# FFN1's first group unit by unit, and the next groups' weight sums in portions

**Profile.** The page is one execution under the profiler, slowest core; times in us unless marked ns, Lnnn a source line. Parts: engine busy times, 40 slices in busy tenths (PEclk is TensorE's granted clock), DMA queues, the critical chain, the costliest instruction groups (busy, mean ns, idle before and its releaser), DMA issues.

```text
span 784.0 us, 11912 instructions; the slowest of 8 cores (779.3 to 784.0 us)
## 1 busy us (share of the span) xinstructions
PE 755.8 (96%) x4426; PEld 688.0 (88%) x4426; DVE 645.3 (82%) x898; ACT 403.6 (51%) x637; POOL 325.9 (42%) x224
## 2 busy tenths in 40 slices
PE   7997899999999999999999999999999999899996
PEld 5787799999999999999999998989877776688885
DVE  3894869897979797979797779699558889999996
ACT  3543254434343434353435355552355668788885
POOL 0259287959595959595959610200001210000000
PEclk8999699999999999999999999999999999999999
DMA  8337313041313131313132367594139888899991
GB/s 242 111 95 198 110 30 133 28 135 33 130 40 122 45 119 50 113 49 114 53 110 63 127 197 250 201 288 140 50 99 315 288 276 278 281 302 323 313 322 67
DMA packets 42513, 122.29 MB, mean 156 GB/s; under 512 B 3800, under 2 KB 5976, under 8 KB 42200
## 3 DMA queue, kind: packets, MB, share of 16 engines
q1 hardware_dynamic: 39120, 111.95, 44.4%
q10 hardware_dynamic: 3336, 9.59, 4.1%
HBM read 121.00 MB, written 3.15 MB: 158 GB/s over the span
## 4 chain that ended last, share of the span: by engine, by line
PE 73%; DVE 10%; issue 3%; DMA 3%; ACT 3%; POOL 1%; ACTq 0%; DVEq 0%
PE ps L661 23%; PE ps L663 23%; PE ps L662 23%; DVE w_lo L484 5%; PE ps L835 2%; DMA w_raw<-weights 2%; ACT w_hi L1122 1%; DMA bias<-bias_rows 1%; POOL f_lo L548 1%; DVE probs L1834 1%; DVE vals L1821 0%; DVE hid_lo L558 0%; POOL bias L632 0%; PE ps L1080 0%; DVE x L1701 0%
## 5 line engine op out<-in xcount | busy, mean ns | idle before, releaser
L661 PE MATMUL ps<-s_hi,f_hi 128*128 128x320 f32 x560 | 174.2, 311 | 5.1 <-DVE up_value L1612 5.1
L662 PE MATMUL ps<-s_lo,f_hi 128*128 128x320 f32 x560 | 173.6, 310 | 0.0
L663 PE MATMUL ps<-s_hi,f_lo 128*128 128x320 f32 x560 | 173.6, 310 | 0.0
L548 POOL TENSOR_TENSOR f_lo<-w_raw,f_hi 128x512 fp32r<-128x512 f32 x84 | 121.5, 1461 | 22.5 <-ACT f_hi L1131 22.4
L661 PE MATMUL ps<-hid_hi,f_hi 128*128 128x320 f32 x352 | 110.8, 315 | 3.6 <-DVE hid_lo L558 3.5
L661 PEld LDWEIGHTS ps<-s_hi,f_hi 128*128 128x128 f32 x560 | 105.7, 189 | 5.9 <-DVE up_value L1612 5.6
L662 PE MATMUL ps<-hid_lo,f_hi 128*128 128x320 f32 x352 | 109.8, 312 | 0.0
L663 PE MATMUL ps<-hid_hi,f_lo 128*128 128x320 f32 x352 | 109.8, 312 | 0.0
L662 PEld LDWEIGHTS ps<-s_lo,f_hi 128*128 128x128 f32 x560 | 105.7, 189 | 0.1
L663 PEld LDWEIGHTS ps<-s_hi,f_lo 128*128 128x128 f32 x560 | 105.7, 189 | 0.0
L484 DVE TENSOR_TENSOR w_lo<-w_raw,w_hi 128x1024 fp32r<-128x1024 f32 x80 | 98.9, 1257 | 5.6 <-ACT w_hi L1122 4.4
(11 more groups left out here) (225 smaller groups left out, 1552.4 us busy)
## 6 DMA issues: line engine op xcount, KB each, us to landing
w_raw<-weights SPq DMA_DIRECT2D x154, 512.0 KB, 6.4
w_wide<-weights SPq DMA_DIRECT2D x54, 512.0 KB, 7.9
x<-x_in SPq DMA_DIRECT2D x4, 640.0 KB, 12.0
bias_rows<-rel_ext ACTq DMA_DIRECT2D x1, 2560.0 KB
bias<-bias_rows ACTq DMA_DIRECT2D x8, 320.0 KB, 7.0
gates<-b_gate ACTq DMA_DIRECT2D x1, 1536.0 KB, 11.4
mem_tok<-mem_in ACTq DMA_DIRECT2D x1, 1024.0 KB, 8.1
g_ffn<-ffn_norm ACTq DMA_DIRECT2D x1, 512.0 KB, 16.6
```

What stands on the lines that cost most here:

```text
L548: nc.gpsimd.tensor_tensor(f_lo[:, f_slot(p), :], whole_piece(p)[0], f_hi[:, f_slot(p), :].bitcast(F32), ALU.subtract).then_inc(f_lo_done, 1)
L661: nc.tensor.matmul(dst, sh, mh, start=start, stop=False)
L662: nc.tensor.matmul(dst, sh, ml, start=False, stop=False)
L663: return nc.tensor.matmul(dst, sl, mh, start=False, stop=stop)
```

**Timings so far.**

| | before |
|---|---|
| time, median of 2 runs | 784.99 us (784.87 to 785.11) |
| profiled execution, its own time | 785.82 us |
| its span, slowest core (core 4) | 784.0 us |
| spans of the eight cores | 779.3 to 784.0 us |
| PE busy | 755.8 us, 96% |
| DVE busy | 645.3 us, 82% |
| ACT busy | 403.6 us, 51% |
| POOL busy | 325.9 us, 42% |

**Reference program.**

```python
def swiglu_ffn(h, w_up, w_down):
    a, b = jnp.split(h @ w_up, 2, axis=-1)
    return (jax.nn.silu(a) * b) @ w_down

def layer(x):                                   # x: (1, 1024, 1024) f32, D_FF = 2816
    x = x + 0.5 * swiglu_ffn(rms_norm(x, ffn1_norm), ffn1_w_up, ffn1_w_down)     # the change acts here
    h = rms_norm(x, mix_norm)
    ...                                          # convolution, banded attention, memory attention, gates
    x = x + y @ w_out
    x = x + 0.5 * swiglu_ffn(rms_norm(x, ffn2_norm), ffn2_w_up, ffn2_w_down)
    return rms_norm(x, final_norm)
```

**Modification.** Three things. The direct products of group 0 take both halves of the rows for each weight unit in turn, where they took two units with one half and then the same two with the other; the loads of the rows are reordered with them. VectorE's weight sums run no further ahead than the end of group 1's pieces while group 1's up steps go on; those of group 2 are made behind the evictions of the down steps of group 0, in portions, and from group 2's up steps on the old rule of four pieces ahead holds again. All low parts of row sums are made on VectorE, where GpSimd made two of the seven (2 and 5). With this the rounding of row sum 6 moves into step (1, 1), and the rounding and low part of hidden group 0 from steps 10 and 11 to 6 and 7.

```diff
--- before.py
+++ after.py
@@ -114,7 +114,7 @@
 
 
 
-DIRECT = ((0, 0), (1, 0), (0, 1), (1, 1), (2, 0), (3, 0), (2, 1), (3, 1))
+DIRECT = ((0, 0), (0, 1), (1, 0), (1, 1), (2, 0), (2, 1), (3, 0), (3, 1))
 
 STEPS = []
 for _g in range(1, GROUPS):
@@ -127,7 +127,7 @@
 
 SUM_AHEAD = 4
 
-ROW_LO_VECTOR = (0, 1, 3, 4, 6)
+ROW_LO_VECTOR = tuple(range(STRASSEN))
 ROW_ORDER = (0, 1, 2, 3, 4, 5, 6)
 
 TWO_ROWS = [m for m in range(STRASSEN) if len(ROW_SUMS[m]) > 1]
@@ -587,7 +587,7 @@
                 f_units.update({up_unit(0, g, s): ("up", g, s) for s in range(4)})
                 f_units.update({down_unit(0, g, c): ("down", g, c) for c in range(2)})
 
-            rows_before = {0: ((0, 0),), 1: ((1, 0),), 2: ((0, 1), (1, 1))}
+            rows_before = {0: ((0, 0),), 1: ((1, 0), (0, 1), (1, 1))}
             for f in range(F_UNITS):
                 for k, r in rows_before.get(f, ()):
                     load_rows(k, r)
@@ -1255,7 +1255,6 @@
             gate_silu(0, 1)
             round_pieces(F_CUT)
             round_rows_1(5)
-            round_rows_1(6)
             gate_silu(0, 0)
             act.dma_start(mem_tok[:], a["mem_in"]).then_inc(mem_loaded, 16)
 
@@ -1266,7 +1265,9 @@
                 if kind == "up":
                     if i < FIRSTS:
                         begin_results(g, i)
-                    if (g, i) == (1, 10):
+                    if (g, i) == (1, 1):
+                        round_rows_1(6)
+                    if (g, i) == (1, 6):
                         for t in (1, 0):
                             round_hidden_1(0, t)
                     if i >= UPS - 2:
@@ -1706,12 +1707,13 @@
             gain_rows(1, 0)
             sum_rows(1)
             gain_rows(0, 1)
+            gain_rows(1, 1)
             add_first_squares(0)
-            gain_rows(1, 1)
             own_row_lo(0)
             sum_rows(3)
             add_first_squares(1)
             own_row_lo(1)
+            own_row_lo(2)
             make_sums(2)
             first_factors()
             sum_rows(4)
@@ -1723,28 +1725,37 @@
             make_sums(6)
             sum_rows(5)
             take_direct(4)
+            take_direct(5)
             sum_rows(6)
-            take_direct(5)
-            own_row_lo(6)
+            own_row_lo(5)
             take_direct(6)
             take_direct(7)
             hidden_product(0, 1)
             hidden_product(0, 0)
             for kind, g, i in STEPS[:-KT]:
-                make_sums(step_piece(kind, g, i) + F_CUT + SUM_AHEAD)
+                if g == 1 and kind == "up":
+
+                    make_sums(min(step_piece(kind, g, i) + F_CUT + 1, UPS))
+                elif g > 0:
+                    make_sums(step_piece(kind, g, i) + F_CUT + SUM_AHEAD)
                 if kind == "up":
                     if (g, i) == (3, 0):
                         scale_memory()
                     if i // 2 in ADDED:
                         add_results(g, i)
+                    if (g, i) == (1, 1):
+                        own_row_lo(6)
+                    if g == 1 and i in (6, 7):
+                        hidden_lo(nc.vector, dve, 0, 7 - i, hid_lo_first)
                     if i >= UPS - 4:
                         scale_result(g, i % 2, 1 if i < UPS - 2 else 0)
-                    if g == 1 and i in (10, 11):
-                        hidden_lo(nc.vector, dve, 0, 11 - i, hid_lo_first)
                 else:
                     if i < 2:
                         hidden_product(g + 1, 1 - i)
                     add_down(g, i)
+                    if g == 0:
+
+                        make_sums(piece_up(2, (2, 2, 5, 7, 9, 9, 9, 9)[i]))
                     if i == KT - 1 and g in MEM_AT:
                         cut_memory(MEM_AT.index(g))
             for d in range(KT):
```

**Effect.** The kernel now needs 1.2% less time.

The kernel takes 776.19 us (median of 8 runs) against 785.46 us (6 runs) before: 9.3 us less, ratio 0.988 with a 95% interval of 0.9865 to 0.9894. The forecast was 775.5 us. The profiled execution spans 773.6 us on its slowest core, core 7; the eight cores lie between 770.3 and 773.6 us. In two of the 8 runs (802.4 and 840.6 us; the other six have a median of 776.0 us) and in every run of the experiments cores of one die of the chip, or of both, had a lower granted clock, so the times of the experiments are given as the median, over the executions, of the slowest core of a die whose four cores all kept a granted clock above 0.983.

What follows compares the result with a forecast made beforehand. FFN1 was taken as bound by TensorE, stopped by VectorE's order where the change acts. 12.3 us at stake less 2.5 us of added costs is near 10 us, so 775.5 us, range 772 to 781.

Steps and rivals of the forecast that it cites:

- VectorE's wait at the loads: At group 2's weight sums: VectorE stands 7.95 and 1.34 us, stopping TensorE; from 75 to 90 us 10.6 us should go.
- 12.3 us were at stake: TensorE's loss where the change acts: 10.6 us for 76 missing matmuls from 75 to 90 us, plus an earlier 1.7 us wait.
- a 1.7 us wait: TensorE's earlier wait for up_value; most of its 1.7 us was claimed to go, with GpSimd freed of its row low parts.
- the start costs 1 us: At the kernel's start: the second direct product needs the second half of x at once, an added 1 us.
- the cost at the start of group 2: At group 2's start: its sums still await loads landing at about 77 to 80 us, an added 0.5 to 1 us.
- the up steps: In the up steps: VectorE takes over one more row low part behind the hidden product, an added 0.5 to 1 us.

**Why the prediction was right in the total, and where it missed.**

The main cause of the gain is the order of VectorE's queue. Before, VectorE reached a weight sum of group 2 whose load was still in flight and stood there for 7.95 us, and 1.34 us at the next, with the evictions of group 1 and the low part of the hidden values behind it; TensorE waited 3.4 us for the one and 3.5 us for the other on the slowest core and ran at a granted clock of 0.50 from 80 to 90 us. The change lets VectorE meet that load later and gets the hidden low part done earlier. In the 55 us after group 1's first product TensorE loses (55 us less the matmuls started, at 0.147 us each) 13.5 us before and 4.2 us after, in the mean of the eight cores: 9.3 us, and the measured time falls by 9.3 us, 785.46 to 776.19. The variants are timed by the span of the slowest core of a die, about 2 us below the device time; by that measure the kernel before took 781.8 to 782.3 us in the variants' runs and the kernel after 774.2 in its own. With the rule for the sums put alone into the kernel before, it took 775.1 us where the kernel before took 781.8. The kernel after with only that rule undone took 776.0 us against 781.8, and VectorE stood 6.69 us at the load again: the rest of the change alone keeps 5.8 us, so the two halves overlap. That the earlier place of the hidden low part removes the wait for it was not tried alone; the traces show the wait in all three kernels with the old place and in none of the five with the new. The Trainium skill, page PSUM — Partial Sum Buffer, section Engine vs sequencer instructions, says that VectorE's queue is a strict FIFO; the trace agrees, since nothing behind the waiting sum ran in those 7.95 us.

- That VectorE's wait at the loads bounds TensorE there, and that it goes with the change, was right. On the slowest core VectorE's wait at loads fell from 9.3 us to 1.1.
- That 12.3 us were at stake was nearly right. The eight cores lost 10.8 to 15.0 us. I had reckoned 0.139 us for a matmul by dividing a window by its count; the start times show 0.147, because the count of a window takes in matmuls that overlap from its neighbours.
- That GpSimd freed of row low parts gives back most of a 1.7 us wait was right in kind and small in size. Alone it gains nothing (783.0 us against 782.3): the wait disappears on three of four cores, but VectorE still stood at the load, and group 1 began 1.2 us later. In the full change it carries more than I gave it: with the two low parts back on GpSimd the loss rises from 4.2 to 7.6 us, for GpSimd is held 3.99 us ahead of a piece that TensorE needs.
- That the start costs 1 us, since the second product needs the second half of the rows at once, was wrong. TensorE does wait for rows, 1.46 us in one stop on the slowest core, but it also did before (1.5 to 2.0 us on four of the eight cores), and its waits for rows and weights together fall from 3.2 to 2.8 us in the mean of the cores. Group 1's first matmul comes at 47.8 us where it came at 48.2. With the old order of products and row loads put back, it came at 51.0 and 52.0 us on two cores: VectorE's operations on the row factors ran beside GpSimd's first low parts and took 4.1 and 5.2 us instead of 1.07, and TensorE waited 1.9 and 3.5 us for them. So without the new order a good part of the gain is lost at the start (777.8 us against 781.8, one reading).
- The mis-sized term is the cost at the start of group 2. I gave it 0.5 to 1 us, for loads that still land at 77 to 80 us, and another 0.5 to 1 us to the up steps. The up steps cost 0.3 us on the slowest core. The turn to group 2 costs most of the 4.2 us: TensorE waits 0.3 to 1.1 us in the down product and 2.1 to 2.2 us before group 2, and three cores run at half clock behind that. The cause is not the loads, for which VectorE waits on one core only, 1.1 us. VectorE has become the full engine, and its weight sums stand in front of the evictions that free the accumulators. With two of these sums moved behind the last eviction, the loss is 1.4 us in the mean of six cores and the slowest core of a die took 769.6 us where the kernel before took 782.3.

So the mechanism was right, and that the total came out within 0.7 us was partly luck: a start that cost nothing and a stake that was 1.2 us larger made up for a turn to group 2 that cost about 3 us more.

**What to carry to other kernels.**

When an engine's in-order queue mixes work that waits for a load with work that others wait for, look in the trace for its idle time by cause and put the first kind behind the second, as late as its own user allows. Then read that engine's windows again: once the wait is gone it may be the full one, and where its remaining work stands between two evictions is the next term; it was worth 2.8 us of loss here (4.2 to 1.4). Try the parts both alone and left out, since a part that gains nothing alone (GpSimd's relief) can be needed once the larger wait is gone.

**What the runs showed of the hardware that I had not expected.**

The same idle time does not always cost the clock. In the kernel after, core 0 waits 2.10 us for the eviction ahead of group 2 and core 7 waits 2.24 us. Core 7's first matmul behind it, and core 0's window from 90 to 95 us:

```profile
91.09 0.41 PE L661 MATMUL ps<-s_hi,f_hi 128*128 128x320 f32 x1 [2.24 <-DVE x L1702]
```

```profile
90.00:95.00 5.00, 5.00 (x34) 5.00 (x35) 3.68 (x4) 2.48 (x6) 3.95 (x3) 1.00 0.01 3
```

Core 0 counts 34 matmuls in that window at a clock of 1.00, core 7 only 16 at 0.66 (1.1 us of the window is still its wait, and the next dozen start 0.27 us apart), and core 4, after 2.10 us, 27 at 0.74. The two levels are 1.2 and 2.4 GHz, and matmuls start every 0.27 or 0.15 us at them. Less its other waits (0.5 us on core 0, 1.14 and 0.26 us on core 7) this stop cost 2.9 us of core 0's loss of 3.4 and 4.7 us of core 7's 6.1. The Trainium skill, page TensorE: Matmul & The Clock Gate, section What's actually happening, says that the array falls to 1.2 GHz when it has been idle and that the moment of a change varies; that three cores come out differently after nearly the same wait agrees.

Short operations of VectorE grow beside GpSimd. The same five operations on 128x128 took 1.07 us ahead of GpSimd's first low part and, in the kernel after with the old order of products and row loads, 4.14 us, the last three of them beside GpSimd. Each of these three starts 0.05 to 0.11 us behind a GpSimd operation of 1.3 us and ends 0.08 to 0.09 us behind its end, as one would that waits for the other to finish, and not as one that runs at a lower rate. A weight sum of 128x512 in the kernel after takes 0.67 us at 78.5 us, when GpSimd is idle, and 1.99 us at 83.9 us beside it. The Trainium skill, page GPSIMD Engine Reference, section Specifications, has GpSimd share its memory interfaces with VectorE, contending with operations of two inputs or in a two-port mode; these numbers agree, and evictions with an input in PSUM kept their 0.81 us at the same time.
